# A state-space pass that scans each head by itself with a broadcast decay column, and another order of the opening

## What was changed

- The third table (`tab[:, 2]`, made by GpSimd in the steps `tr` and stored and reloaded through DRAM) is gone; so are `lmask` and a third of each table transfer.
- `rho` holds a column for each of the 32 heads; each head has a scan of its own with that column broadcast along the steps and the carried state as its initial value (in the last pass two scans, prompt and later tokens).
- VectorE no longer copies the carried state into the scan's input; ScalarE copies it into `s5x`, where the output product reads it, and GpSimd and TensorE wait for that copy.
- The opening's steps stand in another order.

```diff
-FIRST = [
-    ('x', 0), ('pa', 0), ('sq1', 0), ('h1', 0), ('sq1', 1), ('xr', 0, 1), ('sq1', 2), ('pq', 0), ('pb', 0),
-    ('sq1', 3), ('h1', 1), ('tb', 0), ('h1', 2), ('n1', 0), ('h1', 3), ('sq1', 0, 1), ('h1', 0, 1), ('tb', 1),
-    ('us', 0), ('us', 1), ('ts', 0), ('sq1', 1, 1), ('ue', 0), ('tr', 0), ('tt', 0), ('pc', 0), ('c1', 0),
-    ('h1', 1, 1), ('ue', 1), ('us', 2), ('us', 3),
...
-    ('s5', 0), ('bx', 0), ('bx', 1), ('lb', 0), ('ga', 1), ('fv', 2), ('la', 0), ('zst', 3, 1), ('mv', 0),
-    ('lc', 0), ('xe', 2), ('ld', 0), ('xl', 2), ('gg', 3), ('zl', 2), ('s5', 1), ('gl', 3), ('cv', 2),
-    ('ld', 1), ('xl', 3), ('ga', 2), ('xe', 3), ('ge', 3), ('s5', 2), ('s5', 3), ('cv', 3), ('gl', 0, 1),
-    ('s5', 4), ('zl', 3), ('s5', 5), ('ga', 3), ('xl', 0, 1), ('ge', 0, 1), ('gst', 0), ('bx', 2), ('bx', 3),
-    ('s5', 6), ('la', 1), ('s5', 7), ('xe', 0, 1), ('lc', 1), ('lb', 1), ('gl', 1, 1), ('ge', 1, 1), ('s5', 8),
-    ('s5', 9), ('ld', 2), ('gst', 1), ('s5', 10), ('s5', 11), ('ld', 3), ('xl', 1, 1), ('gg', 0, 1), ('s5', 12),
-    ('s5', 13), ('gst', 2), ('xe', 1, 1), ('nls', 0), ('xl', 2, 1), ('wc', 0), ('nls', 1), ('s5', 14), ('s5', 15),
-    ('gg', 1, 1), ('xe', 2, 1), ('gs', 0), ('gld', 0), ('xl', 3, 1), ('wc', 1), ('nl', 0), ('xe', 3, 1), ('s5', 16),
-    ('gst', 3), ('gld', 1), ('gld', 2), ('gld', 3), ('s5', 17), ('ml', 0), ('wc', 2), ('wc', 3), ('gs', 1),
-    ('gs', 2), ('gl', 2, 1), ('gs', 3), ('wc', 4), ('ml', 1), ('glu', 0), ('glu', 1), ('wc', 5), ('oa', 0),
-    ('ge', 2, 1), ('ns', 0), ('x', 0, 1), ('oa', 1), ('ms', 0), ('ms', 1), ('oa', 2), ('oa', 3), ('gg', 2, 1),
-    ('out', 0), ('out', 1), ('out', 2), ('out', 3), ('out', 4), ('out', 5), ('out', 6), ('h2', 0), ('out', 7),
-    ('gl', 3, 1), ('gg', 3, 1), ('ge', 3, 1), ('h2', 1), ('h2', 2), ('sq2', 0),
-]
+FIRST = [
+    ('pa', 0), ('sq1', 0), ('sq1', 1), ('pb', 0), ('sq1', 2), ('xr', 0, 1), ('h1', 0), ('pq', 0), ('h1', 1),
+    ('sq1', 3), ('n1', 0), ('ue', 0), ('h1', 2), ('h1', 3), ('sq1', 0, 1), ('us', 0), ('pc', 0), ('us', 1),
+    ('c1', 0), ('tb', 0), ('h1', 0, 1), ('us', 2), ('us', 3),
...
+    ('s5', 0), ('ga', 1), ('la', 0), ('bx', 0), ('xl', 2), ('bx', 1), ('lc', 0), ('lb', 0), ('tt', 3),
+    ('xe', 2), ('ld', 0), ('cv', 2), ('s5', 1), ('xl', 3), ('ld', 1), ('gl', 3), ('xe', 3), ('zl', 1),
+    ('ga', 2), ('s5', 2), ('s5', 3), ('ge', 3), ('cv', 3), ('gl', 0, 1), ('s5', 4), ('s5', 5), ('ga', 3),
+    ('xl', 0, 1), ('ge', 0, 1), ('la', 1), ('zl', 2), ('bx', 2), ('bx', 3), ('s5', 6), ('xe', 0, 1), ('s5', 7),
+    ('lc', 1), ('lb', 1), ('gl', 1, 1), ('s5', 8), ('ge', 1, 1), ('s5', 9), ('gg', 3), ('ld', 2), ('s5', 10),
+    ('s5', 11), ('zl', 3), ('xl', 1, 1), ('ld', 3), ('gg', 0, 1), ('gst', 0), ('gst', 1), ('s5', 12), ('gld', 0),
+    ('s5', 13), ('xe', 1, 1), ('wc', 0), ('nls', 0), ('xl', 2, 1), ('gst', 2), ('nls', 1), ('xe', 2, 1), ('s5', 14),
+    ('s5', 15), ('wc', 1), ('gld', 1), ('xl', 3, 1), ('gs', 0), ('nl', 0), ('s5', 16), ('xe', 3, 1), ('gg', 1, 1),
+    ('gld', 2), ('gst', 3), ('s5', 17), ('ml', 0), ('wc', 2), ('gld', 3), ('gs', 1), ('gs', 2), ('wc', 3),
+    ('gl', 2, 1), ('gs', 3), ('wc', 4), ('wc', 5), ('glu', 0), ('ml', 1), ('glu', 1), ('ge', 2, 1), ('ns', 0),
+    ('oa', 0), ('oa', 1), ('oa', 2), ('oa', 3), ('ms', 0), ('ms', 1), ('out', 0), ('out', 1), ('out', 2),
+    ('out', 3), ('out', 4), ('out', 5), ('out', 6), ('gg', 2, 1), ('x', 0, 1), ('out', 7), ('h2', 0), ('h2', 1),
+    ('h2', 2), ('gl', 3, 1), ('gg', 3, 1), ('ge', 3, 1), ('sq2', 0),
+]
-        T5, ... = ((6, 3, W5), ...)
-        s5t = {w: [at(f"s5t_{w}_{i}", [P, 3, 2, w], F32, o) for i, o in enumerate(T5)] for w in WIDTHS}
+        T5, ... = ((4, 3, W5), ...)
+        s5t = {w: [at(f"s5t_{w}_{i}", [P, 2, 2, w], F32, o) for i, o in enumerate(T5)] for w in WIDTHS}
...
+        def spans5(gi):
+            return [c for _, c in s5_parts(gi)]
...
# sync
-                    for n, (done, first, second) in enumerate(((cos_done, 1, 1), (sin_done, 2, 3), (trho_done, 0, 0))):
+                    for n, (done, first, second) in enumerate(((cos_done, 1, 1), (sin_done, 2, 3))):
...
# gpsimd
-                    po.tensor_tensor(turned[:, 0], made[:, 0], tab[:, 0], ALU.mult).then_inc(p_made, 1)
+                    for c0, c1 in spans5(gi):
+                        ins = po.tensor_tensor(turned[:, 0, :, c0:c1], made[:, 0, :, c0:c1], tab[:, 0, :, c0:c1], ALU.mult)
+                    ins.then_inc(p_made, 1)
...
                     po.wait_ge(x_made, gt + 1)
+                    po.wait_ge(start_made, gt + 1)
...
-                elif kind == "tr":
-                    po.tensor_tensor(tq[j][0][:], lmask[:]..., rho[:, g]..., ALU.mult).then_inc(trho_done, 1)
...
# scalar
-                    act.activation(rho[0:NP_], pz[0:NP_, 1, 0:GP], ACT.Exp, scale=float(L))
-                    act.activation(rho[NP_:P], pz[NP_:P, 1, GP:G], ACT.Exp, scale=float(L)).then_inc(rho_done, 1)
+                    act.activation(rho[:], pz[:, 1, :], ACT.Exp, scale=float(L)).then_inc(rho_done, 1)
...
-                elif kind == "s5" and j >= 2:
+                elif kind == "s5":
...
+                    for t in () if j == 1 or j >= GP else (j,) if j else (0, 1):
+                        if gi == 0 and t == 0:
+                            act.wait_ge(par_c, 64)
+                            for n in range(2):
+                                act.wait_ge(t_st[n][2], 64)
+                        elif gi:
+                            act.wait_ge(p_done, (gi - 1) * GP + t + 1)
+                        starts = slice(0, 1) if gi < NG - 1 else slice(0, prompts(gi) + 1, prompts(gi))
+                        n = 1 + (gi == NG - 1)
+                        act.activation(s5x[w][t % 2][:, :, starts], carry5[:, 2 * t:2 * t + 2, 0:n], ACT.Copy).then_inc(start_made, 1)
...
# tensor
                         pe.wait_ge(x_made, gt + 1)
+                        pe.wait_ge(start_made, gt + 1)
...
# vector
                 for (c0, c1), (w0, w1) in parts:
-                    tt(into[:, :, w0:w1], prod[:, 0, :, c0:c1], prod[:, 1, :, c0:c1], SUB)
-                if gi < NG - 1:
-                    ins = v.tensor_copy(into[:, :, 0:w:w - 1], carry5[:, 2 * t:2 * t + 2, 0:1].broadcast_to([P, 2, 2]))
-                else:
-                    v.tensor_copy(into[:, :, 0:1], carry5[:, 2 * t:2 * t + 2, 0:1])
-                    ins = v.tensor_copy(into[:, :, k + 1:k + 2], carry5[:, 2 * t:2 * t + 2, 1:2])
+                    ins = tt(into[:, :, w0:w1], prod[:, 0, :, c0:c1], prod[:, 1, :, c0:c1], SUB)
                 link(ins)
-                link(v.tensor_tensor_scan(made[:, 0].rearrange("p q c -> p (q c)"), tab[:, 2].rearrange("p q c -> p (q c)"),
-                                          into[:].rearrange("p q c -> p (q c)"), 0.0, MUL, ADD))
-                tt(made[0:NP_, 1], made[NP_:P, 0], tab[NP_:P, 1], MUL)
-                tt(made[NP_:P, 1], made[0:NP_, 0], tab[0:NP_, 1], MUL).then_inc(w_done, 1)
+                for q in range(2):
+                    g = 2 * t + q
+                    for n, (c0, c1) in enumerate(spans5(gi)):
+                        ins = v.tensor_tensor_scan(made[:, 0, q, c0:c1], rho[:, g:g + 1].broadcast_to([P, c1 - c0]), into[:, q, c0:c1],
+                                                   carry5[:, g, n:n + 1], MUL, ADD)
+                link(ins)
+                for to, of in ((slice(0, NP_), slice(NP_, P)), (slice(NP_, P), slice(0, NP_))):
+                    for c0, c1 in spans5(gi):
+                        ins = tt(made[to, 1, :, c0:c1], made[of, 0, :, c0:c1], tab[of, 1, :, c0:c1], MUL)
+                ins.then_inc(w_done, 1)
```

More of the change, by code:

```diff
@@ L34 @@
 CS, NW = W5, W5 + 1
-WIDE, T_WIDE = 5, (6 * W5 * 4 + 31) // 32 * 32
+WIDE, T_WIDE = 5, (4 * W5 * 4 + 31) // 32 * 32
 KD = D // P
@@ L97 @@
 X_LOAD = 14
```

(65 more changed lines are left out.)

## What the kernel has to compute

```python
def _layer(x, ...):
    z = rmsnorm(x) @ w_in                       # -> xl, gl (512 each) and us (512)
    y_lru = _rglru(causal_conv(xl)) * gelu(gl)
    ys = _s5(us)                                # below
    g = gelu(ys)
    y_ssm = g * sigmoid(g @ w_glu + b_glu)
    x = x + concat(rmsnorm(y_lru), rmsnorm(y_ssm)) @ w_out
    h2 = rmsnorm(x)
    return x + (silu(h2 @ w_gate) * (h2 @ w_up)) @ w_down       # 2816 hidden

def _s5(u):                                     # per head g, u of 16 channels
    lam_bar = exp((lam_re + i lam_im) * dt)     # one complex decay for each of the 64 states
    x[t] = lam_bar * x[t-1] + B_bar @ u[t]      # complex
    y[t] = Re(C @ x[t]) + d * u[t]              # and x[last] is an output
```

## The kernel as it stood

| | busy us of the span | share |
|---|---|---|
| span 2202.7 us; the profiled execution itself took 2204.47 us | | |
| TensorE products (PE) | 2154.3 | 98% |
| TensorE weight loads (PEld) | 2046.7 | 93% |
| VectorE (DVE) | 1494.5 | 68% |
| ScalarE (ACT) | 1051.8 | 48% |
| GpSimd (POOL) | 358.6 | 16% |
| chain that ended last: PE / DVE / ACT | | 85% / 8% / 3% |

### One profiled run, no edit

How to read it: one execution, slowest core, us unless ns; L and a number is a source line. 1 busy time by engine, 2 the same in 40 slices (tenths; PEclk the granted TensorE clock), 3 DMA queues, 4 the chain that set the end, 5 groups by cost and what they waited for, 6 DMA issues and landing times.

```text
span 2202.7 us, 29010 instructions
## 1 busy us (share of the span) xinstructions
PE 2154.3 (98%) x11208; PEld 2046.7 (93%) x11208; DVE 1494.5 (68%) x2314; ACT 1051.8 (48%) x1412; POOL 358.6 (16%) x380
## 2 busy tenths in 40 slices
PE   8998999999999999999999999999999999999997
PEld 4555899999999999999999999999999999999997
DVE  8688565868567568985666576566668885665444
ACT  5363532656444465654434555444556464432222
POOL 6223111011211102421100001111002411100000
PEclk9998999999999999999999999999999999999999
DMA  8896433333345345753353333335346633343332
GB/s 257 246 287 184 136 115 115 115 119 119 106 155 181 105 152 185 223 148 118 122 177 115 115 112 124 115 118 182 119 133 172 171 126 106 115 146 120 126 119 71
DMA packets 200552, 317.67 MB, mean 144 GB/s; under 512 B 97184, under 2 KB 131616, under 8 KB 200160
## 3 DMA queue, kind: packets, MB, share of 16 engines
q1 hardware_dynamic: 200288, 315.58, 46.0%
q0 software_dynamic: 128, 0.23, 0.0%
HBM read 287.07 MB, written 29.08 MB: 144 GB/s over the span
## 4 chain that ended last, share of the span: by engine, by line
PE 85%; DVE 8%; ACT 3%; DMA 1%; POOL 1%; issue 1%; SPq 0%; POOLq 0%; DVEq 0%; ACTq 0%
PE acc L1120 26%; PE acc L1122 25%; PE acc L1121 25%; PE acc L1218 5%; DVE w_hl L1370 1%; PE acc L1230 1%; DVE act_hl L1370 1%; DVE x_acc L1370 1%; PE acc L1252 1%; POOL tmp L767 1%; PE acc L1242 1%; PE acc L1243 1%; DMA zs<-g_dram 1%; DVE rstd L1496 1%; ACT act_hl L1081 1%
## 5 line engine op out<-in xcount | busy, mean ns | idle before, releaser
L1120 PE MATMUL acc<-act_hl,w_hl 128*128 128x416 f32 x2448 | 867.8, 355 | 12.9 <-DVE act_hl L1370 6.3
L1122 PE MATMUL acc<-act_hl,w_hl 128*128 128x416 f32 x2448 | 855.2, 349 | 0.0
L1121 PE MATMUL acc<-act_hl,w_hl 128*128 128x416 f32 x2448 | 855.1, 349 | 0.0
L1370 DVE TENSOR_TENSOR w_hl<-w_raw,w_hl 128x1024 fp32r<-128x1024 f32 x416 | 516.2, 1255 | 58.4 <-ACT w_hl L873 57.6
L1120 PEld LDWEIGHTS acc<-act_hl,w_hl 128*128 128x128 f32 x2448 | 460.7, 188 | 23.8 <-DVE act_hl L1370 9.3
L873 ACT ACTIVATE w_hl<-w_raw 128x1024 fp32r<-128x1024 f32 x416 | 430.9, 1051 | 72.6 <-DMA w_raw<-in_w_ffn 58.8
L1121 PEld LDWEIGHTS acc<-act_hl,w_hl 128*128 128x128 f32 x2448 | 462.4, 189 | 2.3 <-issue 1.9
L1122 PEld LDWEIGHTS acc<-act_hl,w_hl 128*128 128x128 f32 x2448 | 460.7, 188 | 1.0
L1370 DVE TENSOR_TENSOR x_acc<-x_acc,acc 128x416 f32<-128x416 f32 x480 | 266.0, 584 | 160.0 <-PE acc L1122 156.0
L1120 PE MATMUL acc<-ff_hl,w_hl 128*128 128x416 f32 x880 | 311.7, 354 | 1.7 <-DVE w_hl L1370 1.3
L1122 PE MATMUL acc<-ff_hl,w_hl 128*128 128x416 f32 x880 | 306.9, 349 | 0.0
(11 more groups left out here) (209 smaller groups left out, 1852.6 us busy)
## 6 DMA issues: line engine op xcount, KB each, us to landing
w_raw<-in_w_ffn SPq DMA_DIRECT2D x330, 512.0 KB, 3.5
w_raw<-in_w_in SPq DMA_DIRECT2D x60, 512.0 KB, 3.6
w_raw<-in_w_out SPq DMA_DIRECT2D x40, 512.0 KB, 3.2
s5y<-y_dram SPq DMA_DIRECT2D x48, 256.0 KB, 4.6
x_acc<-in_x SPq DMA_DIRECT2D x4, 1664.0 KB, 7.2
out_y<-x_acc SPq DMA_DIRECT2D x8, 832.0 KB, 6.5
s5v<-v_dram SPq DMA_DIRECT2D x48, 128.0 KB, 4.2
w_raw<-in_w_glu SPq DMA_DIRECT2D x10, 512.0 KB, 3.5
```

The costliest lines, as they stand in the source:

```text
L1120: pe.matmul(out, w(0), x(0), start=first, stop=False)
L1121: pe.matmul(out, w(0), x(1), start=False, stop=False)
L1122: return pe.matmul(out, w(1), x(0), start=False, stop=last)
L1370: return v.tensor_tensor(out, x, y, op)
```

## Measured

Change in run time: +0.40%.

The kernel now takes 2213.03 us (median of 8 runs, 2209.3 to 2218.09) against 2204.28 us for the kernel before beside it (8 runs, 2202.65 to 2207.21). The ratio is 1.0040, with a 95% interval of 1.0031 to 1.0049. The profiled execution took 2212.15 us.

What follows compares the result with a forecast made beforehand. With TensorE busy 397.39 of 400 us from 300 us on, only the opening (some 26 us idle) could move: +1 start, -1.5 from 40 to 65, -2 to -3 heads, -1 end, about 4 us less: 2200.5 us, range 2194 to 2208.

Steps and rivals of the forecast that it cites:

- the largest term of the sum: Opening's state-space heads: VectorE hands over sooner, so TensorE idles less and keeps its clock; 2 to 3 us less.
- the scan itself is hardly cheaper: VectorE, per head pair: two short scans take 0.69 us against 0.79 from copy to scan's end; 0.05 to 0.1 us saved.
- nothing behind the opening: From 300 us on TensorE is busy 397.39 of 400 us, so cheaper scans are worth next to nothing there.
- The three small terms: Opening outside the heads: +1 us at the start, -1.5 us from 40 to 65 us, -1 us at the end.
- Two row copies that now stand before the last squares: Start of the opening: two of four row copies (2.22 us together) delay the first products by about 1 us.
- TensorE's wait for parameters from 40 to 65 us: Opening: POOL's four decay-table fills and 16 table transfers go, freeing this stretch of 1.7 us idle; 1.5 us less.
- a split of weights on ScalarE (1.04 us): Opening's end: it leaves the chain from last sum of squares to root; about 1 us gained.
- The slower outcome that was named: TensorE, without filler for about 3.5 us, falls to half clock and ScalarE's copies delay heads: about 2210 us; slower 0.20.

## Looking back

### Why the prediction was wrong

The forecast was 2200.5 us, about 4 us less; measured were 2213.03 us against 2204.28, a ratio of 1.0040 (1.0031 to 1.0049).

**Main cause.** The change's new order of the opening moved transfers, and TensorE then waited for loads. All transfers of this kernel but four small ones are issued by one engine, step after step. In the new order it stood idle from 98.5 to 104.9 us, waiting for a product; only behind that came eight copies into `y_dram` (8.47 us of issues), another 3.8 us of waiting until they had landed, a large row copy and the last table store (5.47 us), mixed with the loads of the first state-space heads. TensorE waited 2.08 us for `s5v`, 0.68 for `u_wide` and 0.69 for `s5y`, and later 2.25 us for an `s5y` load that stood behind sixteen result stores. Its clock fell after such waits: a unit of 16 products after the first took 6.86 us instead of 5.77. From the first gate product of the RG-LRU group to the sum of squares at the heads' end the opening grew from 89.35 to 97.27 us, by 7.9 us: 4.65 us more idle time, and 3.25 us more for the same products. The whole span grew by 7.6 us; what was lost or gained elsewhere nearly cancels. That it is this order of the transfers: with seven transfer steps moved within the change, and nothing else altered, the kernel took 2205.6 us, ratio 1.0004 (0.9995 to 1.0013), and this stretch 90.19 us. With only the transfers in the old order the stretch took 89.81 us, with only the transfers in the new order 98.63.

**The step that failed** is the largest term of the sum, 2 to 3 us gained in the heads "with the clock": VectorE was to do less for each pair of heads and hand over sooner, so that TensorE would wait less and keep its higher clock. The stretch lost 7.9 us instead. The term was priced by VectorE's work alone, and the order was read for VectorE, ScalarE and TensorE only; the place of each store and load in the list of the issuing engine was not looked at. Nor did the gain itself come: TensorE's waits in the heads for `s5x`, which GpSimd makes from VectorE's output, were 5.1 us instead of 5.5, and 5.7 with the new scans in the old order.

**Right: the scan itself is hardly cheaper.** Two scans of 104 columns take 0.76 us, where carry copy and wide scan took 0.79; forecast were 0.69. With the change's code in the old order the kernel took 2206.25 us, ratio 1.0005 (0.9996 to 1.0014). So the new scans, the missing tables and ScalarE's copies together are worth nothing measurable there.

**Right: nothing behind the opening.** TensorE idles 2.58 of 455 us there, as little as before (2.61 of 400).

**The three small terms had the right sign, one of them by luck.** Two row copies that now stand before the last squares were to delay the first products by about 1 us: the sum of squares that these products follow ended its wait at 17.52 instead of 16.47 us, as forecast. The 64 products behind it then took 24.16 us instead of 22.51, at a granted clock of 0.93, which was not forecast; in the five other profiles with this order on TensorE they took 22.51, so the order does not always bring it. TensorE's wait for parameters from 40 to 65 us, 1.67 us before, was to go and went. At the opening's end about 1 us was to be gained, because a split of weights on ScalarE (1.04 us) leaves the way from the last sum of squares to its root. The lag did shrink, from 8.50 us at the heads' end to 7.2 us (the second half of the first output product starts at 247.61 instead of 240.41 us), so about 1.3 us were gained; but it was already down to 7.32 us when that last sum started (235.18 instead of 227.86 us) and 7.16 at the root (236.88 instead of 229.72). Only 0.16 us came where the forecast had it, the rest earlier.

**The slower outcome that was named** was about 2210 us, if TensorE fell to half clock without the early output product that filled its wait at the opening's end, and ScalarE's new copies held up the heads. It came near in its time (2213.03 us), but not for its reason. The missing filler left a wait of 2.72 us, but the clock behind it was 1.00 (236.9 to 247.6 us), in a stretch that still gained. ScalarE's new copies held nothing up: with the old order the code that has them runs as fast as the kernel before.

**What stays open** is how the loss divides among the seven steps. Moving only the k copies and the table store forward put them ahead of the first head's loads and cost a wait of 8.70 us there; parting the result stores alone gave 2211.8 us, ratio 1.0034 (1.0022 to 1.0047), whose interval overlaps the change's.

### What to carry to other kernels

Where one engine issues all transfers in a list, read a new order for that engine first: find where it waits, what stands behind the wait, and which load is needed next. A store or copy that nobody needs soon belongs in a gap of that queue and not in front of a load; and a list that fits one order of the compute engines may block in another, so move single steps and look again.

### What the runs showed of the hardware that was not expected

A block of sixteen small stores kept the issuing engine busy for 7.61 us, about 0.48 us each, and an `s5y` load that TensorE then waited for came out only behind it, although the DMA engines were busy for a mean of only 0.61 of that stretch (165 to 199 us).

A single issue can also hold the issuing engine for microseconds. The issue of a 128 KB load, begun 3.5 us behind that of a row copy of 1664 KB, took 3.59 us by itself, where the median of such issues from 95 to 160 us was 0.42; the load landed 9.6 us after its issue began (the chain above counts 8.70), where the median of such loads was 5.0. Behind the same copy one issue took 5.39 us with the seven steps moved, and one 7.28 us with two steps moved; in the kernel before, one took 3.25 us even ahead of that copy. What held them is not shown.
